# Log decays, keys and small projections computed inside the large input projection, and the two coarsest levels in one PSUM slot

## The diff under test

The log decays of all 12 heads and the keys of branch a are computed in 12 row jobs within the projection's groups and stored in HBM. The decay logits and the transposition of `small_projections` go between units of the projection's first group. The prefetch of head 0, and of the log decays of heads 0 and 1, is issued in the last group. In the gated stage the log decays and keys are loaded; the largest level (left rows times right rows of a chunk) is computed as a 32x32 product into an unused quarter of the slot of the second largest, so that masks and products have 6 slots of 64 instead of 7. Three smaller shifts: two of the convolution's multiply-adds wait an odd unit longer, the decay's copy on ACT goes ahead of the wait for a step's output, and the decay's rest on DVE comes one step earlier.

```diff
 seven_products, SyncE
+            def load_logits(n):
+                ...
+                sp.dma_start(z, logits(n)).then_inc(s_zl, 16)
+            def store_keys(q, p):
+                ...
+                sp.wait_ge(s_lt, n + 1)
+                sp.dma_start(logits(n), cv[:]).then_inc(s_lst, 16)
+                if n < A_HEADS:
+                    sp.wait_ge(s_k, n + 1)
+                    sp.dma_start(heads(groups[logit_q]["keys"], n), z).then_inc(s_kst, 16)
+                if n + 1 < A_HEADS + B_HEADS:
+                    load_logits(n + 1)
...
+                        elif b == 1:
+                            sp.wait_ge(s_lo, UN * q + units)
+                            for n in range(2):
+                                sp.dma_start(C.g_lt[:, n], heads(C.pt_dram[T_AF:T_AF + 2 * P, :], n)).then_inc(C.s_lt_in[n], 16)
+                        elif b == 0:
+                            sp.wait_ge(s_lo, UN * q + units)
+                            sp.dma_start(C.g_q0, C.pt_dram[T_AQ:T_AQ + P, :]).then_inc(C.s_in[0], 16)
+                            sp.dma_start(C.g_k0, C.pt_dram[T_AK:T_AK + P, :]).then_inc(C.s_in[0], 16)
 TensorE
+            def decay_logits(h):
+                low = C.low[0:RANK, h * CH:(h + 1) * CH]
+                for c in range(B_HEADS):
+                    ...
+                    pe.matmul(ps[:, 4 * (1 - h) + c, :], C.wg[:, c * P:(c + 1) * P], low, start=True, stop=True).then_inc(s_pg, 1)
+            def turn_ab():
+                pe.wait_ge(s_C, added[1] + 1)
+                for t in range(NT):
+                    mm = pe.transpose(ps[:, 4, t * 2 * RANK:(t + 1) * 2 * RANK], C.low[0:2 * RANK, t * P:(t + 1) * P], C.ident[0:2 * RANK, 0:2 * RANK])
...
+                            if q == 0 and i < 2:
+                                decay_logits(i)
+                            elif q == 0 and i == 2:
+                                turn_ab()
 ScalarE
+            def log_term(n, step):
+                if step == 0:
+                    ...
+                    act.activation(cv[:], z, ACT.Abs)
+                    act.drain()
+                    act.activation(cv[:], cv[:], ACT.Exp, scale=-1.0)
+                else:
+                    act.drain()
+                    act.activation(cv[:], cv[:], ACT.Ln, bias=1.0).then_inc(s_ln, 1)
+            def keys(n):
+                act.wait_ge(s_kz, n + 1)
+                act.activation(z, z, ACT.Exp).then_inc(s_k, 1)
 VectorE
+            def log_decay(n):
+                dve.wait_ge(s_ln, n + 1)
+                dve.scalar_tensor_tensor(cv[:], z, 0.0, cv[:], ALU.min, ALU.subtract).then_inc(s_lt, 1)
+                if n < A_HEADS:
+                    dve.drain()
+                    dve.tensor_tensor(z, cv[:], z, ALU.subtract).then_inc(s_kz, 1)
...
-                if g in job_at:
+                if g in job_at and u == 0:
                     other_taps(job_at[g])
+                if g - 1 in job_at and u == 0:
+                    other_taps(job_at[g - 1])
+                if g - 1 in keys_at:
+                    log_decay(keys_at[g - 1])
 gated_linear
-        masks = sb("masks", [P, LV + 1, TC])
-        products = sb("products", [P, LV + 1, TC])
+        masks = sb("masks", [P, LV, TC])
+        products = sb("products", [P, LV, TC])
...
-            for step in range(3):
-                log_term(0, step)
             take_decay(0)
             for p in range(4):
                 exps(p)
-            queries_keys(0)
-            for step in range(3):
-                log_term(1, step)
             take_decay(1)
             for p in range(4, 8):
                 exps(p)
-            queries_keys(1)
-            for i in range(4):
-                prepare(2, i)
...
                 for p in exps_at(m):
                     exps(p)
+                for a, i in head_prep(m):
+                    if i == 5:
+                        take_decay(a)
                 act.wait_ge(s_o, m + 1)
...
+                for lev in range(LV):
                     for c in range(2):
+                        x = X[:, hf % RING, lev, j * P + c * TC:j * P + (c + 1) * TC]
+                        if lev < LV - 1:
+                            pe.matmul(levels[c * TC:(c + 1) * TC, lev, :], x, x, start=True, stop=True)
                         else:
+                            pe.matmul(levels[c * TC:c * TC + half, lev - 1, half:], x[:, 0:half], x[:, half:], start=True, stop=True)
```

More of the change, by code:

```diff
@@ L675, in seven_products @@
         s_nl = sem("narrow_lo_ready")
-        s_low = sem("low_moved")
+        s_pg = sem("decay_logits_done")
+        s_gk = sem("decay_logits_taken")
+        s_ab = sem("ab_turned")
+        s_abt = sem("ab_taken")
         s_pad = sem("pad_ready")
@@ L682, in seven_products @@
         s_cst = sem("convolved_stored")
+        s_zl = sem("logits_loaded")
+        s_ln = sem("log_term_ready")
+        s_lt = sem("log_decay_ready")
+        s_kz = sem("key_logits_ready")
+        s_k = sem("keys_ready")
+        s_lst = sem("log_decay_stored")
+        s_kst = sem("keys_stored")
         block = st.enter_context(nc.Block())
@@ L699, in seven_products @@
         spots = [(q, p) for q in range(conv_q[0] + 1, NQ) for p in (0, 3, 6, 9)][2:2 + JOBS]
+        logit_q = next(q for q in range(NQ) if groups[q]["keys"] is not None)
+        keys_at = {UN * q + p: n for n, (q, p) in enumerate([(q, p) for q in range(logit_q + 1, NQ) for p in (0, 3, 6, 9)][2:2 + A_HEADS + B_HEADS])}
+        logits = lambda n: heads(groups[logit_q]["out"], n) if n < A_HEADS else heads(C.pt_dram[T_BF:T_BF + B_HEADS * P, :], n - A_HEADS)
+        heads = lambda ap, n: ap[n * P:(n + 1) * P, :]
+        z = rows[:, PAD:]
         job_at = {UN * q + p: n for n, (q, p) in enumerate(spots)}
@@ L772, in load_rows @@
                 if n == 0:
-                    sp.wait_ge(s_nl, 1)
-                    sp.wait_ge(s_n, 2)
+                    sp.wait_ge(s_kst, 16 * A_HEADS)
+                    sp.wait_ge(s_lt, A_HEADS + B_HEADS)
                 else:
@@ L778, in load_rows @@
                 sp.dma_start(rows[:, PAD:], r[n % C_HEADS * P:(n % C_HEADS + 1) * P, :]).then_inc(s_rl, 16)
+            def load_logits(n):
+                if n == 0:
+                    for b in range(SG):
+                        sp.wait_ge(s_st[b], 16 * ((PLAIN + 16 * (logit_q + 1)) // SG))
+                    sp.wait_ge(s_nl, 1)
+                    sp.wait_ge(s_n, 2)
+                elif n <= A_HEADS:
+                    sp.wait_ge(s_kst, 16 * n)
+                else:
+                    sp.wait_ge(s_lt, n)
+                sp.dma_start(z, logits(n)).then_inc(s_zl, 16)
+            def store_keys(q, p):
+                n = keys_at.get(UN * q + p)
+                if n is None:
+                    return
+                sp.wait_ge(s_lt, n + 1)
[5 more added lines that the diff above has]
+                    load_logits(n + 1)
             def store_rows(q, p):
@@ L788, in store_rows @@
                 sp.dma_start(r[n % C_HEADS * P:(n % C_HEADS + 1) * P, :], cv[:]).then_inc(s_cst, 16)
-            sp.wait_ge(s_eA, 2 * NB // 2 + 2)
-            sp.dma_start(C.low_dram, cv[0:2 * RANK, :]).then_inc(s_low, 16)
+            for n in range(2 * B_HEADS):
+                h, c = n // B_HEADS, n % B_HEADS
+                sp.wait_ge(s_gk, n + 1)
+                sp.dma_start(C.pt_dram[T_BF + c * P:T_BF + (c + 1) * P, h * CH:(h + 1) * CH], stg[:, n % SG, :]).then_inc(s_st[n % SG], 16)
             for q in range(NQ):
@@ L795, in _ @@
                         load_rows(0)
+                    if (q, i) == (logit_q + 1, 2):
+                        load_logits(0)
                     for p in {2: (0, 3), 4: (6,), 5: (9,), 6: ()}[i]:
+                        store_keys(q, p)
                         store_rows(q, p)
-                    if (q, i) == (NQ - 1, 6):
-                        sp.wait_ge(s_cst, 16 * JOBS)
-                        sp.dma_start(cv[0:2 * RANK, :], C.low_dram).then_inc(s_low, 16)
                     for j in range(4):
@@ L880, in bank_free @@
                     pe.wait_ge(s_eA, 8 + 2)
+                    pe.wait_ge(s_gk, j + 1)
                 elif n % NOPS == 0:
                     pe.wait_ge(s_U, 4 * (n // NOPS) + j + 1)
+                    if n == 0:
+                        pe.wait_ge(s_gk, B_HEADS + j + 1)
                 else:
                     pe.wait_ge(s_C, ADDS * (n // NOPS) + added[n % NOPS] + (2 * j + 1 if n % NOPS == 5 else j) + 1)
+                    if n == 1:
+                        pe.wait_ge(s_abt, 1)
+            def decay_logits(h):
+                low = C.low[0:RANK, h * CH:(h + 1) * CH]
+                for c in range(B_HEADS):
+                    if h == 0:
+                        pe.wait_ge((s_eA, s_eD)[c % 2], 4 + 2 + c // 2 + 1)
+                        pe.wait_ge(s_eA, 8 + 2)
+                    else:
+                        pe.wait_ge(s_U, c + 1)
```

(141 more changed lines are left out.)

29 lines of the change are left out of this document (9 added, 20 removed).

## The computation

```python
proj = h @ w_in                       # h: 1024 x 1024, w_in: 1024 x 14368
z = a_f.reshape(b, t, 8, 128)
log_f_a = jnp.logaddexp(jnp.log(lb_h), jnp.log1p(-lb_h) + jax.nn.log_sigmoid(z))   # lb_h is 0 at depth 1
k_a = (1.0 - lb_h) * jax.nn.sigmoid(-z)
o_a = gated_linear_attention(q_a, k_a, a_i, log_f_a)
gk = b_gk @ gla_w_gk + gla_b_gk       # b_gk: 16 columns of proj
log_f_b = jax.nn.log_sigmoid(gk) / 16
o_b = gated_linear_attention(q_b, k_b, b_v, log_f_b)
# S_t = diag(exp(log_f_t)) S_{t-1} + k_t v_t^T,  o_t = S_t^T q_t
...
o_c = gated_delta_rule(...)           # its queries, keys and values pass a short convolution first
```

## Baseline

| | us |
|---|---|
| median of 3 runs | 4485.14 |
| profiled execution | 4486.69 |
| its span | 4484.8 |
| PE busy in the span | 4049.8 |
| DVE busy in the span | 2740.2 |
| ACT busy in the span | 1827.1 |
| POOL busy in the span | 783.6 |

### One profiled run, no edit

One profiled execution on the slowest core, in us unless ns is written; L12 is line 12 of the kernel. 1 busy time (PEld: TensorE's weight loads), 2 busy tenths in 40 slices (PEclk: granted clock), 3 DMA queues, 4 the chain that ended last, 5 costly groups with the idle time before them and its releaser, 6 DMA issues. The chain is left out here.

```text
span 4484.8 us, 65698 instructions
## 1 busy us (share of the span) xinstructions
PE 4049.8 (90%) x25919; PEld 3157.4 (70%) x25919; DVE 2740.2 (61%) x3542; ACT 1827.1 (41%) x3361; POOL 783.6 (17%) x855
## 2 busy tenths in 40 slices
PE   8999889979988988999999999688869968999997
PEld 1788667668866767788887787466558854788786
DVE  1413677751167766555567776488746656756789
ACT  0312466531136543322223443487645523433533
POOL 0200400020040002000200300276523312222001
PEclk9999999989999999999999999699989989999998
DMA  7534421124332114233344443222132147234332
GB/s 264 174 108 159 140 74 50 50 108 161 112 138 80 38 43 142 93 104 122 104 146 145 168 147 127 81 68 81 63 131 77 45 173 290 82 103 150 113 122 80
DMA packets 266929, 522.10 MB, mean 116 GB/s; under 512 B 35160, under 2 KB 71352, under 8 KB 266380
## 3 DMA queue, kind: packets, MB, share of 16 engines
q1 hardware_dynamic: 266640, 518.15, 33.0%
HBM read 365.30 MB, written 152.78 MB: 116 GB/s over the span
## 5 line engine op out<-in xcount | busy, mean ns | idle before, releaser
L958 ACT CAST p_th<-spare 128x1024 fp32r<-128x1024 f32 x156 | 163.7, 1050 | 533.4 <-PE p_ps L910 533.4
L1107 DVE TENSOR_TENSOR p_tl<-spare,p_th 128x1024 fp32r<-128x1024 f32 x156 | 196.8, 1266 | 277.6 <-ACT p_th L958 277.3
L314 PE MATMUL p_ps<-p_wh,hi 128*128 128x512 f32 x896 | 352.5, 393 | 6.6 <-DVE p_wl L482 6.6
L314 PE MATMUL p_ps<-p_wh,lo 128*128 128x512 f32 x896 | 350.5, 391 | 0.0
L314 PE MATMUL p_ps<-p_wl,hi 128*128 128x512 f32 x896 | 350.5, 391 | 0.0
L910 PE MATMUL p_ps<-p_th,p_xh 128*128 128x512 f32 x784 | 307.2, 392 | 15.5 <-DVE p_tl L1107 15.5
L910 PE MATMUL p_ps<-p_tl,p_xh 128*128 128x512 f32 x784 | 305.7, 390 | 0.0
L910 PE MATMUL p_ps<-p_th,p_xl 128*128 128x512 f32 x784 | 305.7, 390 | 0.0
L910 PE MATMUL p_ps<-p_xh,p_th 128*128 128x512 f32 x672 | 262.3, 390 | 2.9 <-DVE p_tl L1107 2.9
L910 PE MATMUL p_ps<-p_xh,p_tl 128*128 128x512 f32 x672 | 261.7, 389 | 0.0
L910 PE MATMUL p_ps<-p_xl,p_th 128*128 128x512 f32 x672 | 261.6, 389 | 0.0
(11 more groups left out here) (487 smaller groups left out, 10511.4 us busy)
## 6 DMA issues: line engine op xcount, KB each, us to landing
spare<-w_in SPq DMA_DIRECT2D x56, 1024.0 KB, 5.4
p_raw<-w_in SPq DMA_DIRECT2D x40, 1024.0 KB, 5.9
pn_dram<-p_stg SPq DMA_DIRECT2D x128, 256.0 KB, 2.1
p_dram<-p_stg SPq DMA_DIRECT2D x112, 256.0 KB, 2.0
m_w<-w_mod SPq DMA_DIRECT2D x12, 2048.0 KB, 12.6
pt_dram<-p_stg SPq DMA_DIRECT2D x96, 256.0 KB, 2.2
zm_ogm<-pn_dram SPq DMA_DIRECT2D x48, 512.0 KB, 10.3
zu_raw<-w_up SPq DMA_DIRECT2D x16, 1024.0 KB, 5.4
```

What stands on the lines that cost most here:

```text
L314: mm = pe.matmul(ps[:, u, :], lhsT, rhs, start=(kk == 0 and q == 0), stop=(kk == KD - 1 and q == 2))
L958: act.copy(th[:, g % 2], (R11, T, R21, R12, R22, R11, R21)[i][:, 2 * u:2 * u + 2]).then_inc(s_hi, 1)
L1107: dve.tensor_tensor(tl[:, g % 2], (R11, T, R21, R12, R22, R11, R21)[i][:, 2 * u:2 * u + 2], th[:, g % 2], ALU.subtract).then_inc(s_lo, 1)
```

## Expected

PE was taken to bound the projection, a chain between PE, DVE and ACT the gated loop. Terms -16 - 21 - 22 + 7 + 9 - 6 = -49 us gave 4436 us, range 4415 to 4460.

## On the chip

Faster: a run takes 1.4% less time than it did.

The changed kernel takes 4423.32 us (median of 4 runs, 4421.89 to 4427.82) beside 4487.37 us of the kernel before in the same comparison: ratio 0.9859, 95% interval 0.9842 to 0.9876, faster by 1.4%. The span of the profiled execution falls from 4484.8 to 4420.1 us, by 64.7 us.

| stretch | before | after | difference |
|---|---|---|---|
| start to first unit of the groups (PE, first `p_xh,p_th`) | 1807.0 | 1803.9 | -3.1 |
| groups (to the start of the last `p_th,p_xl`) | 1014.5 | 1018.7 | +4.2 |
| to the gated stage's first load | 20.6 | 4.3 | -16.3 |
| first load to the first output product (`g_v,g_am`) | 57.6 | 33.8 | -23.8 |
| gated loop, first to last output product | 346.4 | 319.9 | -26.5 |

The account below looks back on a forecast made before the run.

Parts of the forecast that it names:

- The block of small projections: Between projection and gated stage, 2825.9 to 2842.1, nothing beside it: removed outright, -16 us.
- The gated start: Before the gated loop, 58 us: 7 us from log decays loaded ahead, 14 from log work of heads 1 and 2; -21.
- the tables' wait: Gated start, PE's first transposition: with log decays loaded ahead only the tables remain, about 9 us of the 16 us wait.
- The gated loop: ACT and DVE lose passes; at best PE's 44.7 us of idle time go, half taken: -22 us.
- PE hardly loses work: Gated loop: PE's work stays nearly the same, so at best its 44.7 us of idle time go.
- the shared slot that I took for a relief: Gated loop: DVE loses a seventh of its masking, counted within the loop's -22 us.
- The projection, forecast +10 us: Projection's groups: small matmuls +7 us, 12 row jobs +9 us, later multiply-adds -6 us.
- The decay logits: Projection: eight small matmuls, spread over about 14 us at the lower clock, add 7 us at the full one.
- The 12 row jobs: Projection: 12 added row jobs at 0.71 us each, the idle time of a convolution job, add 9 us.
- The price of a convolution job: Convolution's stretch: PE's 17.1 us idle for 24 jobs, 0.71 us each, applied to the added row jobs.
- my 6: Convolution's stretch: later multiply-adds of odd units may give back a third of PE's 17.1 us idle, 6 us.
- The slower case of the prediction: Projection: 12 jobs cost 7 us each, 84 us, loop and taps give nothing, 4539 us; slower by over 0.2%: chance 0.03.

## Looking back

### Why the prediction was right

The forecast was 4436 us, by 49 us of gain; measured were 4423.32 us and 64 us of gain, within 4415 to 4460 us. The main cause: about 40 us come from two stretches ahead of the gated loop, a block of small projections with nothing beside it and a start in which TensorE mostly waited for logarithms and key exponentials; the first is gone, the second short. Some 26 us come from the gated loop, where ScalarE's log work and a late copy of the turned decays no longer hold TensorE. The projection, bound by TensorE, took the work in for 4 us.

1. **The block of small projections, forecast -16 us, measured -16.3.** From the last product of the projection to the gated stage's first load it took 20.6 us, now 4.3. Most of that is paid back in the projection (point 4), where the small projections cost about 12 us.
2. **The gated start, forecast -21 us, measured -23.8** (57.6 to 33.8 us). The mechanism was right: with the log work done again at its old places and all else as changed, the start took 51.7 us, so 17.9 us are that work; no run tells where the other 5.9 us come from. For the tables' wait 9 us was too much; PE's first transposition starts 4.0 us after the first load.
3. **The gated loop, forecast -22 us, half of PE's 44.7 us of idle time, measured -26.5** (346.4 to 319.9 us). The number is near, but the step that led to it failed in its content in three ways, and that it is near is partly luck: a cost that it put at nothing and a gain that it left out offset each other.
   - Nearly all idle time went (45.0 to 2.7 us), not half. "PE hardly loses work" missed that PE's busy time for the same number of matmuls would grow from 301.2 to 317.0 us. The reason is the 32x32 product: with the largest level as a 64x64 product again, and left out of masks and output, the loop took 304.6 us, with PE 298.7 busy; with it masked as a seventh slot 313.4 us. So the narrow shape costs 15.3 us, the smaller masks give 8.8 back, and the shared slot that I took for a relief is a loss of 6.5 us. Put alone into the kernel before, it made that kernel slower, ratio 1.0031 (1.0021 to 1.0041), its loop 363.0 us, in part by a lower granted clock (0.96 of full speed instead of 1.00).
   - Credit for the rest belongs to ScalarE. Its log passes alone, added to the changed kernel, made the loop 346.3 us; with VectorE's passes added too it was 341.3, no longer (the kernel took 4461.08 and 4466.51 us, so a few us for VectorE aren't excluded).
   - The new order of ScalarE's copy and VectorE's rest of the turned decays was left out of my sum, and with the narrow product it is the largest piece: with only the order undone the loop took 354.5 us and the kernel 4461.53 us. In seven heads PE then waits about 2.1 us for VectorE, and the matmuls behind such a wait take 0.79, 0.66 and 1.33 us where they otherwise take 0.50, 0.39 and 0.80, at the lower clock level, through that step and into the next. PE's idle time grew by 16.5 us and its busy time by 18.3 us.
   With order and log work both undone the loop took 371.5 us; the pieces (34.6 and 21.4 us) all but add up to these 51.6. How much the order is worth with 64-wide products wasn't tried; in the loop of the kernel before, with the old order, TensorE waited 13.2 of its 45.0 idle us for the rest of the turned decays, and PEclk was 1.00.
4. **The projection, forecast +10 us, measured +4.2** (1014.5 to 1018.7 us; the same projection as before took 1017.8 us in another trace, so up to 3 us of this is scatter), from three terms that were each mis-sized. The decay logits, with the transposition of branch c's scalars, cost about 12 us, not 7: up to the first unit of the other kind (`p_th,p_xh`) PE took 240.7 us, 228.9 before; the small matmuls take 4.12 and 3.70 us, and the large ones behind the first four run at the lower clock for some 6 us (0.63 to 0.79 us each instead of 0.39). The 12 row jobs cost next to nothing instead of 9 us: PE's wait in their stretch rose from 1.3 to 3.1 us. Other places for them weren't tried. The price of a convolution job didn't carry over. Its wait was a matter of place: with the convolution's multiply-adds one unit later at odd units PE's wait there fell from 17.1 to 7.5 us, 9.6 us instead of my 6, and with only this shift undone it was 17.2 us again and the groups 8.6 us longer.

The slower case of the prediction, row jobs that hold ScalarE's rounding and SyncE's stores for 7 us each, didn't happen. ScalarE did wait 18.4 us for row loads from 2020 to 2280, but its rounding is a unit ahead, and TensorE hardly noticed.

The Trainium skill, "Perfetto Trace Analysis", section Identifying the Most-Contended Engine, says that matmul busy time is a bad measure of the distance to the limit, since matmuls are pipelined. The trace agrees: PE is 99% busy in the changed loop (316.96 of 319.70 us), and yet the loop was 6.5 us shorter with seven slots, and 15.3 us shorter with the 64-wide product left out of the masks.

### What to carry to other kernels

Move work of the side engines from stages where the matrix engine waits for them into a stage that the matrix engine bounds, and price it by where the wait for it would end, not by its length: 12 row jobs of up to four ScalarE passes cost 1.8 us of waiting here. Before a product is made smaller to save another engine's columns, look whether its weight width differs from that of its neighbours; the narrower product cost 15.3 us over 96 steps here, though it is a quarter of the size. In a loop that is all but full, list every operation whose result the matrix engine waits for, and place it ahead of waits for something else.

### What was not expected of the hardware

- Matmuls of 128x64 weights, then 128x32, then 128x64: 1.18 us for the step's level products against 0.96 with one width, though the middle product is a quarter of the size. The profile shows no idle time there, only busy time. Why is not shown.
- With the order of the decays' copy undone, each of seven waits of about 2.1 us of TensorE inside a dense loop was followed by the lower clock level: right behind five of them the pair of 64x512 matmuls took 0.79 us instead of 0.50, and PEclk of the loop was 0.94 instead of 1.00. The length of the wait alone doesn't settle it. In the kernel before, waits of 0.8 to 1.35 us at the same place were followed by the full level, one of 1.97 us by the lower one (PEclk 0.74 from 3085 to 3090) and one of 1.98 us again by the full one (PEclk 1.00 from 3116 to 3121). And in the kernel before, with only the largest level's product put into the shared slot, the level fell at 2995 us after waits of 0.93 and 0.81 us.
- Four 16-row matmuls in the middle of a full stream (eight records, 4.12 us) were followed by the lower level too, for some 6 us, with TensorE busy all the time. The second four (3.70 us) were not, and no run tells why.
